# Two chunks of weights change places in each layer of a fused block: retention queries between the two latent key-and-value chunks

**Profile.** The page is one execution under the profiler, slowest core; times in us unless marked ns, Lnnn a source line. Parts: engine busy times, 40 slices in busy tenths (PEclk is TensorE's granted clock), DMA queues, the critical chain, the costliest instruction groups (busy, mean ns, idle before and its releaser), DMA issues.

```text
span 1269.4 us, 18707 instructions
## 1 busy us (share of the span) xinstructions
PE 1235.1 (97%) x7429; PEld 1029.3 (81%) x7429; DVE 906.3 (71%) x1463; ACT 646.2 (51%) x1046; POOL 103.2 (8%) x163
## 2 busy tenths in 40 slices
PE   7999999999999999999999999999999999999998
PEld 3566778888888887887999987878888787999986
DVE  7998777666688997687655645588997686665553
ACT  4344555775546664545443544555665545444341
POOL 6400011101000200201000002000200201000000
PEclk9999999999999999999999999999999999999999
DMA  7636566435555445355665664554445455555552
GB/s 260 200 102 197 165 228 189 135 126 163 162 169 166 149 149 186 128 167 166 211 188 183 184 190 159 168 187 161 157 148 173 137 166 166 192 189 184 183 187 78
DMA packets 71957, 215.73 MB, mean 170 GB/s; under 512 B 16256, under 2 KB 19744, under 8 KB 71744
## 3 DMA queue, kind: packets, MB, share of 16 engines
q1 hardware_dynamic: 65008, 206.43, 51.2%
q0 software_dynamic: 2112, 6.97, 1.7%
q10 hardware_dynamic: 4752, 1.14, 0.4%
HBM read 209.01 MB, written 3.15 MB: 167 GB/s over the span
## 4 chain that ended last, share of the span: by engine, by line
PE 84%; DVE 8%; ACT 5%; issue 1%; DMA 1%; POOL 1%; DVEq 0%; POOLq 0%; ACTq 0%
PE acc L686 18%; PE acc L688 18%; PE acc L687 18%; PE acc L665 6%; PE acc L664 6%; PE acc L666 6%; PE acc L625 3%; DVE weights_lo L1759 1%; PE mixed L1000 1%; PE mixed L1100 1%; ACT junk L1266 1%; ACT weights_hi L1232 1%; PE turned L1059 1%; DVE h_T L1789 1%; DVE junk L1792 1%
## 5 line engine op out<-in xcount | busy, mean ns | idle before, releaser
L1759 DVE TENSOR_TENSOR weights_lo<-weights_raw,weights_hi 128x1024 fp32r<-128x1024 f32 (+1 forms) x304 | 356.0, 1205 | 72.9 <-ACT weights_hi L1232 71.4
L1232 ACT ACTIVATE weights_hi<-weights_raw 128x1024 fp32r<-128x1024 f32 (+1 forms) x304 | 305.2, 1042 | 74.5 <-DMA weights_raw<-stream_dram 74.0
L686 PE MATMUL acc<-weights_hi,act_F_hi 128*128 128x512 f32 (+1 forms) x728 | 296.0, 407 | 7.1 <-DVE act_F_lo L1789 2.7
L688 PE MATMUL acc<-weights_hi,act_F_lo 128*128 128x512 f32 (+1 forms) x728 | 286.8, 394 | 0.0
L687 PE MATMUL acc<-weights_lo,act_F_hi 128*128 128x512 f32 (+1 forms) x728 | 286.8, 394 | 0.0
L686 PEld LDWEIGHTS acc<-weights_hi,act_F_hi 128*128 128x128 f32 x728 | 137.4, 189 | 41.1 <-issue 5.2
L688 PEld LDWEIGHTS acc<-weights_hi,act_F_lo 128*128 128x128 f32 x728 | 137.4, 189 | 31.4
L687 PEld LDWEIGHTS acc<-weights_lo,act_F_hi 128*128 128x128 f32 x728 | 137.6, 189 | 28.6
L664 PE MATMUL acc<-act_F_hi,weights_hi 128*128 128x256 f32 x528 | 149.9, 284 | 0.0
L666 PE MATMUL acc<-act_F_lo,weights_hi 128*128 128x256 f32 x528 | 148.8, 282 | 0.0
L665 PE MATMUL acc<-act_F_hi,weights_lo 128*128 128x256 f32 x528 | 148.7, 282 | 0.0
(11 more groups left out here) (339 smaller groups left out, 1950.7 us busy)
## 6 DMA issues: line engine op xcount, KB each, us to landing
weights_raw<-stream_dram SPq DMA_DIRECT2D x306, 512.0 KB, 3.6
weights_raw_more<-stream_dram SPq DMA_DIRECT2D x58, 512.0 KB, 3.6
gains<-rows_dram POOLq DMA_DIRECT2D x12, 512.0 KB, 4.9
weights_raw<-stream_dram SPq DMA_DIRECT2D x6, 416.0 KB, 3.0
weights_raw<-stream_dram SPq DMA_DIRECT2D x4, 384.0 KB, 3.6
x_T<-x_in_dram SPq DMA_DIRECT2D x4, 256.0 KB, 6.3
ssm_bc<-ssm_bc_dram SPq DMA_DIRECT2D x1, 1024.0 KB, 8.6
u_scratch<-u_T ACTq DMA_DIRECT2D x4, 256.0 KB, 5.9
```

The lines of the kernel that those rows point to most:

```text
L686: pe.matmul(o, xh, wh, start=first and kk == 0, stop=False)
L688: i = pe.matmul(o, xl, wh, start=False, stop=last and kk == s["nk"] - 1)
L1232: act.activation(high(s, slice(0, n)), whole(s, slice(0, n)), ACT.Copy).then_inc(hi_made, 1)
L1759: dve.tensor_tensor(low(s, slice(0, n)), whole(s, slice(0, n)), high(s, slice(0, n)).bitcast(F32), ALU.subtract).then_inc(lo_made, 1)
```

**Old kernel.**

| | us |
|---|---|
| median of 3 runs | 1271.32 |
| lowest, highest | 1271.26, 1272.36 |
| profiled execution, own time | 1271.43 |
| its span | 1269.40 |
| PE busy in the span | 1235.1 |
| DVE busy | 906.3 |
| ACT busy | 646.2 |
| granted TensorE clock, mean | 0.997 |

**Computes.**

```python
for l in range(DEPTH):
    h = rms_norm_2(x, ln_mix_pre[l])
    proj = h @ w_in[l]
    c_q, c_kv, k_pe, conv_u, r_q, r_k, r_v, r_g, gate_logits = jnp.split(proj, points, axis=-1)
    # latent attention: both come out of small normed latents
    q = (rms_norm_2(c_q, q_norm) @ w_uq)       # 256 rows of weights, 768 columns
    kv = (rms_norm_2(c_kv, kv_norm) @ w_ukv)   # 128 rows of weights, 1024 columns
    # retention: rotary embedding on queries (r_q) and keys (r_k), 512 columns each
    q = apply_rope(q.reshape(B, S, RET_HEADS, RET_DK), cos, sin)
    k = apply_rope(k.reshape(B, S, RET_HEADS, RET_DK), cos, sin) * (RET_DK ** -0.5)
    ...  # attention, retention, convolution, gates, output, feed-forward
```

**Patch.** In the list of chunks of each layer, ret.0 moves between ukv.0 and ukv.1. `add` gets a first index so that single chunks can be listed.

```diff
-    def add(name, n, width, ktiles):
+    def add(name, n, width, ktiles, first=0):
         slots = [(k, min(2, ktiles - k)) for k in range(0, ktiles, 2)]
-        for i in range(n):
+        for i in range(first, n):
             chunks.append((f"{name}{i}", width, slots))
...
-        add(f"L{l}.ukv.", 2, 512, KVR // P)
-        add(f"L{l}.ret.", 6, 512, DT)
+        for i in range(2):
+            add(f"L{l}.ukv.", i + 1, 512, KVR // P, i)
+            add(f"L{l}.ret.", i + 1, 512, DT, i)
+        add(f"L{l}.ret.", 6, 512, DT, 2)
```

**Outcome.** The edit hardly moved the run time (+0.14%).

The changed kernel takes 1272.95 us (median of 22 runs, 1271.86 to 1274.20) against 1271.24 for the kernel before in the same rounds (1269.87 to 1272.55). The ratio is 1.0014 with a 95% interval of 1.0008 to 1.0019, so the change costs 1.0 to 2.4 us, by the middle of the interval 1.8. A second set of rounds gave 1.0013 (1.0004 to 1.0021). The predicted +0.9 us was half of it.

A forecast was written before the change was run, and what follows sets the result against it. PE was taken to bound the kernel, busy 97% of the span, so only its stops could move. Removed stops of -2.37 and added ones of +3.25 gave +0.9 us, a median of 1272.2; range 1269.8 to 1274.2.

The forecast's parts named there:

- What is removed: PE's stop ahead of ret.0, behind ukv.1, goes entirely: -1.09 us in layer 0, -1.28 in layer 1, -2.37 together.
- Weights in time for ret.0: VectorE's low parts for ret.0 are ready before PE wants them, slack 0.6 us in layer 0; nothing is paid.
- What is added, layer 1: Two stops at ret.1 while VectorE reads ret.0 out, 0.52 and 0.87 us; with the second restart a loss of 1.55.
- What is added, layer 0: Stops at ret.1 while VectorE reads ret.0 out; its rope starts 0.15 us later than in layer 1, loss 1.70.
- a start more than 1 us behind ret.0's end: Sign against the forecast: VectorE's rope on ret.0 starting that late; 0.4 to 0.5 us was expected.
- Rival B: The load ahead of ret.0's rope takes 5.3 us and lengthens the stop at ret.1: +4.3 us, 1275.6; chance 0.09.
- the burst becomes thinner: In SP's queue, full loads behind three short slots, one taking 5.3 us, thin out as ukv.1's half-size load moves back.
- Rival A: Reading ret.0 out delays nobody, so only the removal ahead of ret.0 counts: -2.37 us, 1269.0; chance 0.09.
- Rival C: The new stops at ret.1 bring PE's granted clock to half: 1.0 us more per layer, +2.9, 1274.2; chance 0.03.
- Behind the stretch: After ret.1 every engine meets the same program with the same distances, so the shift is carried to the end unchanged.
- The sum: Over both layers, stops removed at ret.0 and added at ret.1 give +0.9 us, 1272.2 as a median.

The follow-up runs named there:

- the kernel with the sooner copy: The kernel before, old chunk order, with ScalarE making one high part fewer before it copies ukv.0 out; ratio 0.9984 to the kernel before, 1269.7 us.
- the kernel with ScalarE's copy: The changed kernel, but ScalarE copies ret.0 out of the accumulators and VectorE turns the queries in SBUF; 0.9981 both times, 1269.1 and 1269.2 us.
- the held kernel: The changed kernel, but PE waits at ret.0's first slot until ukv.0 has been copied out; 1279.6 and 1278.1 us, one run each.

**Why the prediction was right, and where its size was off.**

- **What is removed.** Predicted 1.09 and 1.28 us; the stretch without stops (29.37) puts the old stops at 1.07 and 1.23. Right, and the cause is shown by the kernel with the sooner copy, whose only edit takes the load's wait from ahead of the copy.
- **Weights in time for ret.0.** Right. PE went from ukv.0 into ret.0 and through it without a wait; VectorE's mla_rope began 345.25 - 344.66 = 0.59 us later against 0.53.
- **What is added, layer 1.** Predicted 1.55, measured 1.47. The stop before the first tile 0.50 (0.52 predicted), before the second 841.69 - 839.44 - 1.48 = 0.77 (0.87 predicted): PE went on 0.05 us behind the end of VectorE's last read, not 0.13.
- **What is added, layer 0.** Predicted 1.70, measured 2.22. This is the term that was mis-sized, by 0.5 us, and it is all of the error of the sum; the other terms, off by 0.07 and 0.08, cancel. The prediction took the rope's start from VectorE's backlog (0.53 behind ret.0's end) and took the load for on time, at the 3.71 us of the earlier trace rows. The load took 0.7 us longer and set the start, 1.07 behind. The prediction had named a start more than 1 us behind ret.0's end as a sign that it is wrong, and in layer 0 that sign came, in both profiles of the changed kernel (1.07 and 1.03): the path to the stop was the predicted one, but in this layer what held the rope up was not.
- **Rival B** named just this load, with a price taken from the earlier trace rows, and gave it 0.09 for 5.3 us. It came about at about a third of that price, in one layer of two. The argument against it was that loads issued at one per 2.79 us had landed fast; but the row behind that argument lay behind a stop of PE, which the change removed. The prediction even said that the burst becomes thinner. It does: the load issued at 343.7 took 4.3 us where the one issued at 343.6 had taken 5.3. But what followed stayed at 4.2 instead of returning to 3.6.
- **Rival A** (both stops gone) did not happen, and the kernel with ScalarE's copy shows what it needs: reading in 1.1 us, with 1.40 of cover. Its time of 1269.0 was then met within 0.2 us. The rule on rotating banks (the Trainium skill, Perfetto Trace Analysis, "Matmuls") came out here only where the chunk between lasts longer than the reading out, 11.16 us against 3.76 or 1.40 against ScalarE's 1.1; both orders of the diff rotate, and the traces have stops in both.
- **Rival C** (the clock) did not happen in the changed kernel: 1.00 at stops of 1.07 and 0.61.
- **Behind the stretch** the shift was carried on as it was: 451.3 and 419.2 us in both kernels.
- **The sum.** -2.37 + 3.25 = +0.9 predicted, 3.69 - 2.30 = +1.39 in the profiles, 1.0 to 2.4 over many runs. What the profiles leave unexplained, 0.3 to 0.4 us, is within the interval. The median fell inside the range of 1269.8 to 1274.2. The range is wide enough for either value of the load; that the sum came within 1 us owes something to layer 1, whose loads were fast in both profiles of the changed kernel.

**What to carry to other kernels.**

With two pairs of accumulators in turn, the thing to price for each chunk is the time to read it out, counted from when the reading engine gets to it, against the time of the chunk between it and its successor in the pair. What reaches beyond is a stop. Before reordering, look at what stands ahead of the late read in its engine's program: here one slot less of preparation ahead of one copy, in the old order, was worth 2.0 us. The new order was worth 2.4 us once the read was moved to the engine that does it in 1.1 us instead of 3.76; by itself it lost 1.8. And a duration read behind a stop is a duration with that stop: if the change takes it away, price the transfers behind it once more.

**What was not expected of the hardware.**

- The same 512 KB load, at the same pace of one per 2.79 us, lands in 3.3 to 3.6 us or in 4.1 to 4.5, and keeps to one of the two for four loads and more, in the same kernel and even in the same execution (4.2 in layer 0, 3.5 in layer 1).
- The granted clock fell to 0.50 behind stops of 3.84, 3.10, 2.67 and 2.59 us and stayed at 1.00 behind stops of 2.41 and 1.77, all amid full-size matmuls. Amid the small matmuls of the earlier trace rows it was 0.50 behind a stop of 2.17, so in these traces the length of the stop alone does not sort the cases. The row of such a stop of the held kernel in layer 1, with the clock at 1.00 in the windows around it:

```profile
833.09 0.47 PE L690 MATMUL acc<-weights_hi,act_F_hi 128*128 128x512 f32 x1 [2.41 <-ACT mla_v_T L1335]
...
832.00:836.00 4.00, 2.91 (x13) 2.41 (x14) 3.79 (x21) 3.07 (x7) 0.00 (x0) 1.00 0.33 121
```

- PE goes on 0.05 us behind the end of a VectorE read at the second tile (359.51 to 359.56), and 0.14 at the first (357.16 to 357.30).
